# Gelu branch and short convolution in turns of their own, two-element roots on GpSimd

## The edit

The four short convolutions, one burst before, are spread: two between the gelu products, one after the values product, one behind the root of the norm. The gelu is cut into a first step (square, inner polynomial) and an end step (tanh, last product), with other work between. gm_norm becomes gm_gelu, gm_stats for both blocks of tokens, one gm_root for both, and a norm of two passes over 512 columns in the place of three. The root of every two-element mean (norms of both blocks, but for those of per-head norms and one of the expert layer) is one scale-and-add on DVE and one power of -0.5 on GpSimd. The weights and turns of the weave are set anew.

```diff
-    FILL1 = [0, 10, 20, 23, 27, 29, 33, 37, 42, ...]
+    FILL1 = [1, 4, 14, 22, 26, 26, 34, 34, 38, ...]
-    WT1, GW, W1N, W1K, W1Q, W1A, W1R = [0.65, 1.0, 5.0], 5, 6.9, 5.3, 5.63, 7.77, 6.0
+    WT1, W1N, W1K, W1Q, W1A, W1R = [0.65, 1.0, 5.0], 6.9, 5.67, 6.45, 8.94, 6.9
+    W1S, W1G = 1.01, [1.75, 0.24, 0.79, 0.54, 1.3]
...
-            for t in range(4):
+            def short():
                 st = step("short")
...
-            yield from paced(gemm("gelu", pairs(wb, 20, 4), 8, rhs, hall, to_u), W1R)
+            for _ in gemm("gelu", pairs(wb, 20, 4), 8, rhs, hall, to_u):
+                if len(begun) > 1:
+                    ud.append(gelu_end(begun.pop(0)))
+                yield W1R * 0.6
+                short()
+                yield W1R * 0.4
+            ud.append(gelu_end(begun.pop(0)))
...
+            yield W1G[0]
+            short()
+            yield W1S
+            for tb in range(2):
+                st = step("gm_gelu")
+                st.bk = vals.bks[tb]
+                gelu_fields(st, 512, GV[:, tb, :], st.bk.ps[:, :])
+                begun.append(st)
+            yield W1G[1]
+            stats, root, at6 = Stat.take(), Stat.take(), Scr.take()
+            for tb in range(2):
+                gelu_end(begun[tb])
+                st = step("gm_stats")
...
+            yield W1G[2]
+            st = step("gm_root")
...
+            yield W1G[3]
+            short()
+            yield W1S
             for tb in range(2):
                 st = step("gm_norm")
...
-            yield GW
+                yield W1G[4]
...
+        def scaled_mean(src, scale, eps, w, done, root, final=1.0):
+
+            v = RS[0:src.shape[0], 0:w]
+            by = float(1 / final ** 2)
+            E.wait_ge(rs_end[0])
+            ts(v, src, float(scale * by), float(eps * by), MUL, ADD).then_inc(done[0])
+            rs_end[0] = root
...
-            rsqrt(st.sc.v[:, 2:4], o.bk.ps[:, 0:2], st.scale, st.eps, 2, st.rs, final=st.final, out=o.bk.out)
+            scaled_mean(o.bk.ps[:, 0:2], st.scale, st.eps, 2, o.bk.out, st.rs, final=st.final)
...
         def gm_norm(st):
-            gelu(st)
-            gv, s, a, b = st.GV, st.sc2.v, st.s1.v, st.s2.v
-            E.wait_ge(st.done)
-            E.wait_ge(st.sc2.free, st.s1.free, st.s2.free)
-            E.wait_ge(E.tick(e.bn_stats(s[:, 0:6], gv)))
-            E.wait_ge(E.tick(e.bn_aggr(a[:, 0:2], s[:, 0:6])))
-            E.wait_ge(rsqrt(b[:, 0:1], a[:, 1:2], 1.0, 4e-6, 1, None))
-            E.wait_ge(E.tick(ts(gv, gv, a[:, 0:1], b[:, 0:1], SUB, MUL)))
-            E.wait_ge(st.gr)
-            E.wait_ge(E.tick(tt(gv, gv, st.GR[:, 0:512], MUL)))
-            tt(gv, gv, st.GR[:, 512:1024], ADD).then_inc(st.norm[0])
+            gv, tb = st.GV, st.tb
+            E.wait_ge(st.rdy, st.gr)
+            E.wait_ge(E.tick(stt(gv, gv, st.stats.v[:, 2 * tb:2 * tb + 1], st.GR[:, 0:512], SUB, MUL)))
+            stt(gv, gv, st.root.v[:, tb:tb + 1], st.GR[:, 512:1024], MUL, ADD).then_inc(st.norm[0])
...
     def pool_program(e):
         E = Engine(e, own["pool"])
 
+        E.wait_ge(E.tick(e.memset(RS[:, 144:192], -0.5)))
+
+        def mean(st):
+            E.wait_ge(st.o.bk.out)
+            e.tensor_tensor(st.sc.v[:, 2:4], RS[:, 0:2], RS[:, 144:146], ALU.pow).then_inc(st.rs[0])
+
+        def gm_root(st):
+            E.wait_ge(st.mean)
+            e.tensor_tensor(st.root.v[:, 0:2], RS[:, 0:2], RS[:, 144:146], ALU.pow).then_inc(st.done[0])
```

More of the change, by code:

```diff
@@ L369, in gemm @@
             fields(n, st)
-            if st.bk.out == "held":
+            if st.bk.out == "held" and kind != "gelu":
                 emptied(st.bk)
@@ L698, in build @@
     WT0 = [2.26, 0.67]
-    FILL1 = [0, 10, 20, 23, 27, 29, 33, 37, 42, 44, 47, 49, 50, 53, 55, 57, 59, 60, 61, 64, 65, 67, 69, 70, 71, 73, 75, 75, 77, 79, 83, 84, 86, 87]
+    FILL1 = [1, 4, 14, 22, 26, 26, 34, 34, 38, 40, 43, 51, 51, 53, 54, 54, 57, 58, 59, 61, 64, 66, 68, 70, 72, 74, 75, 75, 78, 80, 84, 84, 87, 91]
     FILL2 = [32, 36, 37, 39, 44, 48, 54, 57, 58, 65, 72, 74, 76, 81, 90, 96]
-    WT1, GW, W1N, W1K, W1Q, W1A, W1R = [0.65, 1.0, 5.0], 5, 6.9, 5.3, 5.63, 7.77, 6.0
+    WT1, W1N, W1K, W1Q, W1A, W1R = [0.65, 1.0, 5.0], 6.9, 5.67, 6.45, 8.94, 6.9
     WT2 = [1.0, 1.0, 1.0]
@@ L853, in gelu_fields, with gelu_end @@
             st.sq, st.in_, st.th = P.next("gelu_sq"), P.next("gelu_in"), P.next("gelu_th")
-            st.done = st.sc.out = emptied(st.bk)
+        def gelu_end(a):
+            step("gelu_end").a = a
+            a.done = a.sc.out = emptied(a.bk)
+            return a.done
         def main():
@@ L919, in rest @@
             sd = []
-            for t in range(4):
+            def short():
                 st = step("short")
-                st.t, st.l, st.sc, st.ZS, st.B, st.rdy, st.b = t, l, Scr.take(), ZS, Bc, list(cd2), list(bd)
+                st.t, st.l, st.sc, st.ZS, st.B, st.rdy, st.b = len(sd), l, Scr.take(), ZS, Bc, list(cd2), list(bd)
                 st.y = P.next("short_y")
@@ L927, in rest @@
             ud, vd = [], []
+            begun = []
             def to_u(n, st):
                 gelu_fields(st, 512, row(GU[:, 2 * n:2 * n + 2, :]), st.bk.ps[:, :])
-                ud.append(st.done)
-            yield from paced(gemm("gelu", pairs(wb, 20, 4), 8, rhs, hall, to_u), W1R)
+                begun.append(st)
[6 more added lines that the diff above has]
+            ud.append(gelu_end(begun.pop(0)))
             st = step("values2")
@@ L943, in rest @@
             vals = st
+            yield W1G[0]
[5 more added lines that the diff above has]
+                gelu_fields(st, 512, GV[:, tb, :], st.bk.ps[:, :])
+                begun.append(st)
+            yield W1G[1]
[3 more added lines that the diff above has]
+                st = step("gm_stats")
+                st.tb, st.GV, st.rdy, st.stats, st.sc = tb, GV[:, tb, :], begun[tb].done, stats, at6
+                st.done = at6.out = P.next("gm_stats")
+            sdone = st.done
+            yield W1G[2]
+            st = step("gm_root")
+            st.stats, st.root, st.rdy, st.mean, st.done = stats, root, sdone, P.next("gm_mean"), P.next("gm_root")
+            rdone = st.done
+            yield W1G[3]
+            short()
+            yield W1S
             for tb in range(2):
                 st = step("gm_norm")
[L946 to L950, removed]
+                st.tb, st.GV, st.GR, st.gr, st.stats, st.root, st.rdy = tb, GV[:, tb, :], GR, t_gr, stats, root, rdone
+                st.norm = stats.out = root.out = P.next("gm_norm")
                 vd.append(st.norm)
-                yield
-            yield GW
+                yield W1G[4]
             gd = []
@@ L2425, in gelu, with gelu_end @@
             e.activation(s, st.src, ACT.Square).then_inc(st.sq[0])
-            E.wait_ge(st.in_)
-            e.activation(s, s, ACT.Tanh, scale=GELU).then_inc(st.th[0])
+        def gelu_end(st):
+            a = st.a
+            s = a.sc.v[:, 0:a.w]
+            E.wait_ge(a.in_)
+            e.activation(s, s, ACT.Tanh, scale=GELU).then_inc(a.th[0])
         def gate1(st):
@@ L2609, in act_program @@
                      load=load, split=split_step, square=square, x_parts=x_parts, rsb=rsb, v_first=v_first, y_out=y_out, y_out_w=y_out, up_gate=up_gate, up_gate_w=up_gate, hsums=hsums, copy=copy, glu=glu, q=q, values1=values1, values3_out=values3_out,
-                     scores=scores, scores_pen=scores_pen, att_turn=att_turn, conv_z=conv_z, gelu=gelu, gm_norm=gelu, gate1=gate1,
+                     scores=scores, scores_pen=scores_pen, att_turn=att_turn, conv_z=conv_z, gelu=gelu, gm_gelu=gelu, gelu_end=gelu_end, gate1=gate1,
                      gate2=gate2, rope_load=rope_load, rope_table=rope_table, shift=shift, rw_low=rw_low, decay=decay, v_low=v_low, v_mix=v_mix,
@@ L2886, in gelu, with gelu_end, gm_stats @@
             tt(s, s, st.src, MUL).then_inc(st.in_[0])
-            E.wait_ge(st.th)
-            stt(st.dst, s, 1.0, st.src, ADD, MUL).then_inc(st.bk.out[0])
-        def gm_norm(st):
-            gelu(st)
-            gv, s, a, b = st.GV, st.sc2.v, st.s1.v, st.s2.v
-            E.wait_ge(st.done)
-            E.wait_ge(st.sc2.free, st.s1.free, st.s2.free)
-            E.wait_ge(E.tick(e.bn_stats(s[:, 0:6], gv)))
-            E.wait_ge(E.tick(e.bn_aggr(a[:, 0:2], s[:, 0:6])))
-            E.wait_ge(rsqrt(b[:, 0:1], a[:, 1:2], 1.0, 4e-6, 1, None))
-            E.wait_ge(E.tick(ts(gv, gv, a[:, 0:1], b[:, 0:1], SUB, MUL)))
-            E.wait_ge(st.gr)
-            E.wait_ge(E.tick(tt(gv, gv, st.GR[:, 0:512], MUL)))
-            tt(gv, gv, st.GR[:, 512:1024], ADD).then_inc(st.norm[0])
+        def gelu_end(st):
+            a = st.a
+            E.wait_ge(a.th)
+            stt(a.dst, a.sc.v[:, 0:a.w], 1.0, a.src, ADD, MUL).then_inc(a.done[0])
+        def gm_stats(st):
+            s, a = st.sc.v[:, 6 * st.tb:6 * st.tb + 6], st.stats.v[:, 2 * st.tb:2 * st.tb + 2]
+            E.wait_ge(st.rdy)
```

(16 more changed lines are left out.)

## The program it belongs to

```python
h = rms_norm(x, norm_mix_pre[l])
proj = h @ w_in[l]
# proj is cut into c_q, c_kv, k_rope, sc_b, sc_c, sc_x, cf_a, cf_g, gm_u, gm_v, gates
y_a = mla_branch(...) @ w_o_mla[l]
y_b = short_conv_branch(sc_b, sc_c, sc_x, sc_conv_w[l]) @ w_o_sc[l]
y_c = conformer_branch(...) @ w_o_cf[l]
y_d = gmlp_branch(jax.nn.gelu(gm_u), jax.nn.gelu(gm_v), gm_ln_g[l], gm_ln_b[l],
                  gm_ws[l], gm_bs[l]) @ w_o_gm[l]
# gmlp_branch: u * (layer_norm(v) mixed over tokens by gm_ws, plus gm_bs)
# short_conv_branch: b * (three taps along the tokens over c * x)
# rms_norm: x * rsqrt(mean(x * x) + eps) * gain
```

## Baseline

| | before |
|---|---|
| median of 3 runs | 2828.19 us (2828.08 to 2832.55) |
| the profiled execution, time / span | 2826.45 us / 2824.7 us |
| PE matmul busy | 2603.9 us (92%) |
| DVE busy | 1949.6 us (69%) |
| ACT busy | 1285.6 us (46%) |
| POOL busy | 350.5 us (12%) |
| chain that ended last | PE 73%, DVE 16%, ACT 5%, issue 4% |
| mean granted TensorE clock | 0.952 |

### Its profile

One profiled execution on the slowest core, in us unless ns is written; L12 is line 12 of the kernel. 1 busy time (PEld: TensorE's weight loads), 2 busy tenths in 40 slices (PEclk: granted clock), 3 DMA queues, 4 the chain that ended last, 5 costly groups with the idle time before them and its releaser, 6 DMA issues.

```text
span 2824.7 us, 52188 instructions
## 1 busy us (share of the span) xinstructions
PE 2603.9 (92%) x20994; PEld 2423.6 (86%) x20994; DVE 1949.6 (69%) x3287; ACT 1285.6 (46%) x1939; POOL 350.5 (12%) x292
## 2 busy tenths in 40 slices
PE   7979889998799899899989999899888899999999
PEld 7879889988799899888878899888777888888887
DVE  5888767568887675676665676757565557566688
ACT  4445344444453444443333444343333447464576
POOL 0000000000000000000000000000000246455486
PEclk9999999999999999998989999989899799999999
DMA  5444445544444355342024355432032357576687
GB/s 197 155 142 150 142 134 182 181 162 153 140 147 150 130 185 179 122 142 76 18 75 150 120 186 177 156 120 76 17 103 95 131 180 251 199 234 223 199 304 263
DMA packets 135614, 433.90 MB, mean 154 GB/s; under 512 B 15408, under 2 KB 26032, under 8 KB 135120
## 3 DMA queue, kind: packets, MB, share of 16 engines
q1 hardware_dynamic: 94912, 286.25, 30.6%
q0 software_dynamic: 36512, 140.53, 14.7%
q10 hardware_dynamic: 3952, 3.79, 0.5%
HBM read 429.46 MB, written 1.05 MB: 152 GB/s over the span
## 4 chain that ended last, share of the span: by engine, by line
PE 73%; DVE 16%; ACT 5%; issue 4%; DMA 1%; POOL 0%; DVEq 0%; ACTq 0%; POOLq 0%
PE ps L1844 21%; PE ps L1846 20%; PE ps L1845 20%; PE ps L1849 12%; DVE wl L2633 4%; DVE b L2637 3%; DVE b L2645 2%; ACT wh L2315 2%; DVE SC L2645 1%; PE ps L1852 1%; DVE SC L2637 1%; DVE X L2637 0%; ACT SC L2394 0%; ACT b L2325 0%; DVE SC L2641 0%
## 5 line engine op out<-in xcount | busy, mean ns | idle before, releaser
L2633 DVE TENSOR_TENSOR wl<-wf,wh 128x1024 fp32r<-128x1024 f32 (+2 forms) x620 | 729.2, 1204 | 251.6 <-ACT wh L2315 246.8
L1844 PE MATMUL ps<-b,wh 128*128 128x256 f32 x2832 | 819.9, 289 | 89.6 <-DVE wl L2633 38.8
L1845 PE MATMUL ps<-b,wh 128*128 128x256 f32 x2832 | 807.4, 285 | 0.0
L1846 PE MATMUL ps<-b,wl 128*128 128x256 f32 x2832 | 806.1, 285 | 0.0
L2315 ACT ACTIVATE wh<-wf 128x1024 fp32r<-128x1024 f32 (+2 forms) x620 | 625.2, 1038 | 259.6 <-PE ps L1846 227.2
L1844 PEld LDWEIGHTS ps<-b,wh 128*128 128x128 f32 x2832 | 549.6, 194 | 101.2 <-issue 73.5
L1845 PEld LDWEIGHTS ps<-b,wh 128*128 128x128 f32 x2832 | 550.2, 194 | 0.2
L1846 PEld LDWEIGHTS ps<-b,wl 128*128 128x128 f32 x2832 | 549.2, 194 | 0.0
L1844 PE MATMUL ps<-HH,wh 128*128 128x256 f32 x1264 | 376.1, 298 | 37.9 <-DVE wl L2633 37.8
L1845 PE MATMUL ps<-HL,wh 128*128 128x256 f32 x1264 | 363.7, 288 | 0.0
L1846 PE MATMUL ps<-HH,wl 128*128 128x256 f32 x1264 | 363.4, 287 | 0.0
(11 more groups left out here) (224 smaller groups left out, 3481.2 us busy)
## 6 DMA issues: line engine op xcount, KB each, us to landing
wf<-in_w_in_b SPq DMA_DIRECT2D x112, 512.0 KB, 4.1
wf<-in_w_in SPq DMA_DIRECT2D x80, 512.0 KB, 3.8
wf<-in_w_ffn_g SPq DMA_DIRECT2D x44, 512.0 KB, 3.5
wf<-in_w_ffn_u SPq DMA_DIRECT2D x44, 512.0 KB, 4.5
wf<-in_w_out SPq DMA_DIRECT2D x32, 512.0 KB, 3.5
wf<-in_w_ffn_out SPq DMA_DIRECT2D x32, 448.0 KB, 4.0
wf<-in_ffn_wg SPq DMA_DIRECT2D x22, 512.0 KB, 3.5
wf<-in_ffn_wu SPq DMA_DIRECT2D x22, 512.0 KB, 4.4
```

The source lines that it names most:

```text
L1844: e.matmul(o, stat[0], mov[0], start=first, stop=False)
L1845: e.matmul(o, stat[0], mov[1], start=False, stop=False)
L1846: return e.matmul(o, stat[1], mov[0], start=False, stop=end)
L2633: e.tensor_tensor(u.wlo, u.buf, u.whi.bitcast(F32), SUB).then_inc(u.lo[0])
```

## Expected

PE's chain of waits was taken to set the time: 2828 us less 26 us (waits and clock in block one's mixes) and 6 us (roots), plus 2 us of new waits, gives 2798 us, 8 times in 10 between 2784 and 2816.

## Timing with the edit

The kernel now needs 1.4% less time.

The changed kernel takes 2787.7 us (median, 2783.2 to 2792.3) where the one before takes 2828.1 us: a ratio of 0.9855, 95% interval 0.9842 to 0.9867. That is 41 us less by the ratio and 40.4 us by the two medians, of four executions each.

A forecast was written before the change was run, and what follows sets the result against it.

The forecast's parts named there:

- PE gets 11 us of waits for low parts back in each layer: Block one's mix: 7 to 8 us of each 9.9 us wait for DVE's weight parts, 3 to 4 of the other 10.
- 2 us of clock in each layer: Block one's mix, behind the long wait: a quarter of 8 us lost to the clock, by 0.75, comes back.
- A root takes 0.9 us less at 6 or 7 places, 6 us: Two-element roots PE waits for: DVE's 1.5 us chain becomes a 0.6 us GpSimd power, about 6 us in all.
- 2 us for new waits: Whole kernel: 2 us added to the forecast time for new waits that the new order makes.
- The rival, 4 us for a power and every norm exposed: All 21 norms: 4 us power exposes each by 2.5 us, 50 us, ending near 2852 us; slower given 0.04.

## Afterwards

### Why the prediction was right, and where its terms were off

**Main cause.** PE is the engine that sets the time, and each weight reaches it in two parts, of which DVE makes the low one. DVE had two lumps in the mix of block one, four short convolutions in 7 us and gelu, norm and root of the values in 14 us, and the low parts of the next weights stood behind them. PE sat idle for 9.9 us in one piece in each layer and ran at a reduced clock behind it. Cut into turns at places that fit, the lumps are gone: PE's longest wait for low parts between 60 and 210 us is 2.6 us, its waits for them over the whole kernel fell from 78.7 to 52.4 us, and the granted clock is 1.00 in every stretch measured from 98 to 342 us of layer 0. With the lump of the values put back alone, one wait of 8.6 us and a stretch at clock 0.50 returned, and the kernel took 2805.2 us in the place of 2787.7 (half of the gain, by the ratios to the kernel before). With the short convolutions put back into one burst alone it took 2790.0 us, which is not clear of noise. The roots are the smaller part: 6.5 us when changed alone, 13.6 us (5 to 22) when taken out of the change (2797.8 us). All this holds with the order of the other work fitted to the turns, on which more below.

**The total.** 2798 us was forecast, 2787.7 us measured, inside 2784 to 2816. The measured size is a third above the forecast one. The forecast gain was 22 us of waits for low parts, 4 us of clock and 6 us of roots, less 2 us of new waits, 30 us. The profiled executions have 26.3, 15.2 and 8.5 us, less 14.2 us of new waits and with 2.2 us in smaller rows, 38.0 us. The mechanism is the one forecast; two of the terms were far too small, with opposite signs.

- *PE gets 11 us of waits for low parts back in each layer.* Right, and a little too small: 12.6 us in the first layer's window of 60 to 210 us (19.9 to 7.3) and 14.0 us in the second's of 630 to 790 us (21.3 to 7.3). PE's whole time without work in the two mixes fell by less, 9.8 and 9.6 us, since new waits took a part back.
- *2 us of clock in each layer.* This is the term that was mis-sized most. The same matmuls take 8.2 us less in the first layer's mix and 3.2 us less in the second's, 11.4 us in the place of 4, and 15.2 us over the kernel. I priced one stretch of 8 us behind the long wait. The clock had also been low at 108 to 122 us (0.72 and 0.79), behind waits of 2.4 and 3.6 us, at 280 to 300 us and at 340 to 360 us (0.91 each), and the stretches that answer to these, up to 18 us earlier, are all at 1.00 now. The Trainium skill says in "TensorE: Matmul & The Clock Gate", part 1, that the gate sets the ratio by how busy PE has been recently; this trace agrees: 8 us without a matmul, then 0.75 over the next 8 us. Not all of the gain can be put down to shorter waits. In the changed kernel a wait of 2.56 us for low parts stands in both layers, at 122.22 and at 669.35 us; around it the granted clock is 1.00 in the first (114 to 130 us) and 0.91 in the second (668 to 688 us). The same holds for one set of waits late in the attention work: 1.00 at 260 to 280 us, 0.91 at 808 to 828 us. So equal waits cost a clock loss in one place and none in another, and some of the 8.2 us of the first layer may be luck of that kind; what decides was not tested.
- *A root takes 0.9 us less at 6 or 7 places, 6 us.* Right in total, at six places. The 0.6 us put down for the power with its two handovers was a guess with no row behind it. Measured, from the end of DVE's first instruction to PE, it is 0.82 us, of which the power is 0.69 us; the chain that it replaces took 1.62 us by the same count, so 0.80 us are saved. Changed alone, the roots gave 6.5 us, with an interval of 2.8 to 10.5 us, and PE's waits for them fell by 4.8 us. In the full change they fell by 8.5 us, but 5.3 us of that are two waits that the new order removes by itself. That DVE got 27 us of small instructions off its back beside it brought little: PE does not wait for DVE in most of those places.
- *2 us for new waits.* Far too small, 14.2 us. PE waits 7.9 us more for ACT's copies in attention, which now has its turns between others (12.2 after 4.3 us), 3.6 us more for ACT's high parts and 2.7 us more for the last taps of the long convolution (1.4 us in each layer). This error and the one of the clock cancel for the most part, which is why the total is so near; that is luck.
- *The rival, 4 us for a power and every norm exposed*, did not happen: of the changed kernel's 23 powers, 21 take about 0.7 us and two take 1.64 us, and PE waits for four of them.

**What the prediction did not see** is that without the new list of turns and the new weights of the weave the change brings nothing. The forecast has no term for them. With the new structure and the old numbers the kernel took 2828.5 us (ratio 1.0012), with the new numbers and the old structure 2837.7 us (1.0054), each no better than before; only both together give 41 us. With only the list of turns of the gate products set back, half of the gain was left (0.9929); with only the weights set back, nothing (1.0021). A split gelu keeps a PSUM bank until its end step. Where too much stands between the two steps, PE waits for that bank (two waits, 4.1 and 5.3 us, in each layer), and where the long convolution ends late in the order, PE waits for its taps, mean and root (3.6, 1.6 and 1.0 us). With the old numbers and the gelu of u in one step again, so that its bank is free at once, the kernel took 2821.5 us: the waits for a gelu's end fell by 8.4 us, and those for low parts rose by 6.8 us. The interval held because the numbers given were fitted ones, not because the reasoning covered them. Which numbers would be best, and what share of the loss with the old weights is due to each of these waits, was not measured.

### What to carry to other kernels

Where engines run fixed programs, look for the longest stretch in which an engine makes nothing that the critical engine needs; its busy time hides it, and splitting it into turns can win back the wait and the clock behind it. A split step holds its buffer until its second half, so the order around it must be fitted anew: a structure and its schedule are to be judged together, and neither can be dropped by a test of one alone. For tiny operands a chain of dependent instructions can be dearer than one slower instruction on an idle engine, handovers included, but only those that someone waits for pay.

### What the runs showed of the hardware that was not expected

A power on GpSimd of 128x2 elements took 0.69 us, and 1.64 us at two places (73.13 and 620.33 us). In both cases DVE had begun a subtraction of two SBUF tiles 0.14 us before the power and went on with a second one. The first case, on GpSimd and on DVE:

```profile
73.13 1.64 POOL L3409 TENSOR_TENSOR SC<-RS 128x2 f32<-128x2 f32 x1 [0.37 <-DVE RS L2679]
```

```profile
72.99 2.36 DVE L2670 TENSOR_TENSOR wl<-wf,wh 128x1024 fp32r<-128x1024 f32 x2
```

At 354.15 us, with 0.69 us, DVE was idle. The Trainium skill says in "GPSIMD Engine Reference", section 1, that GpSimd's SBUF interfaces are shared with VectorE, with contention for DVE instructions with two SBUF inputs. The two slow powers agree with that, but such an instruction beside the power is not enough. At 1427.64 us the same subtraction ran beside a power and began 0.03 us after it; the power took 0.71 us and the subtraction 1.24 us, where others take 1.22 or 1.23 us:

```profile
1427.64 0.71 POOL L3409 TENSOR_TENSOR SC<-RS 128x2 f32<-128x2 f32 x1 [45.81 <-DVE RS L2679]
```

```profile
1427.67 1.24 DVE L2670 TENSOR_TENSOR wl<-wf,wh 128x1024 fp32r<-128x1024 f32 x1
```

The order of the starts goes with the slow cases in all eight kernels here that use the power: each power above 0.75 us (two in each kernel at 1.64 us, and two more at 2.73 us in the one with the old weights) began 0.13 to 0.17 us after such a subtraction, and where the subtraction began 0.02 to 0.03 us after the power, it took 0.71 us. A fused operation of DVE with two SBUF inputs that began 0.21 us after the power at 160.64 us did not slow it visibly either (0.72 us). No run took the DVE work away or moved its start, so that the order is the cause is not shown.
